# Transposing h itself for the router, with the token's norm applied in the bias operation

## The diff under test

TensorE transposes `h` and not `hn`. The gain `norm_moe` is multiplied into the router weights once by GpSimd, and the reciprocal root of each token is applied with the bias in one VectorE operation per tile, which reads the logits of even and odd tiles from two banks. VectorE's order in a turn is: logits of tile t-3, the sums of tile t, the copy of tile t-1, the normalised rows of tile t-1. `xg` is cleared ahead of the loop.

```diff
+            def hT_copy(u):
+                dve.wait_ge(h_tr, 2 * u + 2)
+                if u >= 2:
+                    dve.wait_ge(r_done, u - 1)
+                dve.tensor_copy(hT[:, u % 2, 4:8, :].rearrange("p k n -> p (k n)"), bank[5][:, :]).then_inc(hT_set, 1)
+
+            def normed_rows(t):
+                dve.wait_ge(h_rs, t + 1)
+                if t >= 2:
+                    dve.wait_ge(hn_stored[t % 2], 16 * (t // 2))
+                dve.scalar_tensor_tensor(hn[:, t % 2, :], h[:, t, :], ss_h[:, t:t + 1], g_moe[:], ALU.mult, ALU.mult).then_inc(hn_set, 1)
+
+            def logits(t):
+                dve.wait_ge(r_done, t + 1)
+                dve.wait_ge(h_rs, t + 1)
+                n = NG + NF
+                dve.scalar_tensor_tensor(lg[:, t, :], bank[6 + t % 2][:, t * n:(t + 1) * n], ss_h[:, t:t + 1], b_r[:], ALU.mult, ALU.add).then_inc(lg_set, 1)
+
+            dve.memset(xg[:].rearrange("p a n -> p (a n)"), 0.0).then_inc(xg_zero, 1)
+            dve.wait_ge(router_in, 64)
             for t in range(NT + 1):
+                if t >= 3:
+                    logits(t - 3)
                 if t < NT:
                     h_rows(NT + t)
                 if t:
-                    u = t - 1
-                    dve.wait_ge(h_tr, 2 * u + 2)
-                    if u >= 2:
-                        dve.wait_ge(r_done, u - 1)
-                    dve.tensor_copy(hT[:, u % 2, 4:8, :].rearrange("p k n -> p (k n)"), bank[5][:, :]).then_inc(hT_set, 1)
-                if t < NT:
-                    dve.wait_ge(h_rs, t + 1)
-                    if t >= 2:
-                        dve.wait_ge(hn_stored[t % 2], 16 * (t // 2))
-                        dve.wait_ge(h_tr, 2 * (t - 1))
-                    dve.scalar_tensor_tensor(hn[:, t % 2, :], h[:, t, :], ss_h[:, t:t + 1], g_moe[:], ALU.mult, ALU.mult).then_inc(hn_set, 1)
-            dve.memset(xg[:].rearrange("p a n -> p (a n)"), 0.0).then_inc(xg_zero, 1)
+                    hT_copy(t - 1)
+                    normed_rows(t - 1)
+            logits(NT - 2)
+            logits(NT - 1)
...
-            dve.wait_ge(r_done, NT)
-            dve.wait_ge(router_in, 64)
-            link(dve.tensor_tensor(lg[:], bank[6][:, 0:NT * (NG + NF)].rearrange("p (t n) -> p t n", n=NG + NF),
-                                   over_tiles(b_r[:], NG + NF), ALU.add))
+            dve.wait_ge(lg_set, NT)
...
+            pool.wait_ge(router_in, 64)
+            pool.tensor_tensor(w_r[:], w_r[:], g_route.unsqueeze(2).broadcast_to([P, KD, NG + NF]), ALU.mult).then_inc(router_set, 1)
...
-                def hn_T(u):
-                    pe.wait_ge(hn_set, u + 1)
+                def h_T(u):
+                    pe.wait_ge(h_set, NT + u + 1)
...
-                            last = pe.transpose(bank[4 + j][:, k * P:(k + 1) * P], hn[:, u % 2, d * P:(d + 1) * P], ident)
+                            last = pe.transpose(bank[4 + j][:, k * P:(k + 1) * P], h[:, u, d * P:(d + 1) * P], ident)
...
-                    pe.wait_ge(router_in, 64)
+                    pe.wait_ge(router_set, 1)
+                    if u >= 2:
+                        pe.wait_ge(lg_set, u - 1)
                     for k in range(KD):
-                        last = pe.matmul(bank[6][:, u * (NG + NF):(u + 1) * (NG + NF)], hT[:, u % 2, k, :], w_r[:, k, :],
+                        last = pe.matmul(bank[6 + u % 2][:, u * (NG + NF):(u + 1) * (NG + NF)], hT[:, u % 2, k, :], w_r[:, k, :],
```

More of the change, by code:

```diff
@@ L136, in build @@
         tri_ones = at("tri_ones", 2.6, [P, 2, P], bf16)
-        cols = at("cols", 3.7, [P, 20])
-        g_mix, g_merged, b_four = cols[:, 0:8], cols[:, 8:16], cols[:, 16:20]
+        cols = at("cols", 3.25, [P, 28])
+        g_mix, g_merged, b_four, g_route = cols[:, 0:8], cols[:, 8:16], cols[:, 16:20], cols[:, 20:28]
         half_neg = at("half_neg", 3.8, [P, 1])
@@ L210, in build @@
         hT = at("hT", 187, [P, 2, KD, P])
-        lg = at("lg", 80, [P, NT, NG + NF])
+        lg = at("lg", 184, [P, NT, NG + NF])
         c_d = at("c_d", 81.2, [P, NT, NG])
@@ L289, in build @@
         xr_loaded = [sem(f"xr_loaded{i}") for i in range(4)]
-        gmoe_in, router_in, filled = (sem(n) for n in ("gmoe_in", "router_in", "filled"))
+        gmoe_in, router_in, filled, router_set, lg_set = (sem(n) for n in ("gmoe_in", "router_in", "filled", "router_set", "lg_set"))
         h_sq, h_rs, hn_set, h_tr, hT_set, r_done = (sem(n) for n in ("h_sq", "h_rs", "hn_set", "h_tr", "hT_set", "r_done"))
@@ L723, in _ @@
                     act.wait_ge(h_set, NT + t + 1)
+                    if t:
+                        act.wait_ge(h_sq, t)
                     act.activation(junk_h[:], h[:, t, :], ACT.Square, accum_out=ss_h[:, t:t + 1]).then_inc(h_sq, 1)
@@ L1456, in _ @@
                 if n == 1 and t >= 1:
-                    hn_T(t - 1)
+                    h_T(t - 1)
                 if n == 1 and t >= 2:
@@ L1460, in _ @@
             route(NT - 2)
-            hn_T(NT - 1)
+            h_T(NT - 1)
             route(NT - 1)
@@ L1541 @@
     arrays["w_dn"] = np.ascontiguousarray(np.asarray(inputs["w_down"]).reshape(NF, 2, P, D).transpose(0, 2, 1, 3)).reshape(NF, P, 2 * D)
-    rows = [np.asarray(inputs[name]).reshape(-1, P) for name in ("norm_mix", "g_attn_out", "g_four_out", "b_four")]
+    rows = [np.asarray(inputs[name]).reshape(-1, P) for name in ("norm_mix", "g_attn_out", "g_four_out", "b_four", "norm_moe")]
     arrays["cols"] = np.ascontiguousarray(np.concatenate(rows, 0).T)
```

## The program it belongs to

```python
def rmsnorm(x, g):
    y = x * lax.rsqrt(jnp.mean(x * x, axis=-1, keepdims=True) + RMS_EPS)
    return y * g

# in reference(): T = 1024 tokens, D_MODEL = 1024
h = h + hybrid_mixer(...)                    # ends in merged @ w_out
hn = rmsnorm(h, norm_moe[layer])
h = h + hierarchical_moe(hn, ...)
# in hierarchical_moe(): 4 groups, 8 experts in each
coarse = (xt @ w_rc) + b_rc
fine = (xt @ w_rf) + b_rf
# top-1 group by coarse, top-2 experts by fine inside the group,
# then y += combine[:, e] * ((silu(xt @ w_gate[e]) * (xt @ w_up[e])) @ w_down[e])
```

## The kernel as it stood

| what | value |
|---|---|
| median of 3 runs | 866.09 us (863.75 to 866.35) |
| the profiled execution | 866.4 us, its span 864.2 us |
| TensorE busy | 765.3 us (89%) |
| VectorE busy | 475.4 us (55%) |
| ScalarE busy | 334.0 us (39%) |
| GpSimd busy | 276.3 us (32%) |
| TensorE's share of the chain that ended last | 86% |

### Its profile

One profiled execution on the slowest core, in us unless ns is written; L12 is line 12 of the kernel. 1 busy time (PEld: TensorE's weight loads), 2 busy tenths in 40 slices (PEclk: granted clock), 3 DMA queues, 4 the chain that ended last, 5 costly groups with the idle time before them and its releaser, 6 DMA issues.

```text
span 864.2 us, 10856 instructions
## 1 busy us (share of the span) xinstructions
PE 765.3 (89%) x3884; PEld 591.1 (68%) x3884; DVE 475.4 (55%) x664; ACT 334.0 (39%) x519; POOL 276.3 (32%) x274
## 2 busy tenths in 40 slices
PE   4999999999999998999992699999999999999500
PEld 3877888998677777888882477776667777667300
DVE  5337122211456565635447477677777767777177
ACT  5520000001356676412221455555554554554032
POOL 0000000000277864421012235444444544452146
PEclk9999999998999999999995699999999999999855
DMA  8813010219910101136229469999999999993195
GB/s 314 300 44 97 1 49 7 86 49 122 242 38 26 34 30 61 62 106 266 88 86 377 149 227 362 378 365 367 371 351 354 356 374 353 367 364 127 51 394 207
DMA packets 47744, 172.88 MB, mean 200 GB/s; under 512 B 11714, under 2 KB 22227, under 8 KB 39124
## 3 DMA queue, kind: packets, MB, share of 16 engines
q1 hardware_dynamic: 38484, 155.51, 50.0%
q0 software_dynamic: 9216, 16.80, 5.4%
HBM read 161.52 MB, written 27.54 MB: 219 GB/s over the span
## 4 chain that ended last, share of the span: by engine, by line
PE 86%; DVE 5%; DMA 3%; issue 2%; ACT 2%; POOL 0%; SPq 0%; POOLq 0%; ACTq 0%; DVEq 0%
PE bank L368 17%; PE bank L369 17%; PE bank L370 17%; PE bank L1523 13%; PE bank L1383 5%; PE bank L1485 3%; PE bank L1364 3%; PE bank L1356 2%; PE bank L1333 2%; PE bank L1452 1%; DVE fin L1126 1%; DMA y_pair<-y_rows 1%; PE bank L1306 1%; PE bank L1508 1%; PE bank L1444 1%
## 5 line engine op out<-in xcount | busy, mean ns | idle before, releaser
L1081 DVE TENSOR_TENSOR gu_lo<-gu_raw,gu_hi 128x2048 fp32r<-128x2048 f32 x64 | 146.2, 2287 | 53.3 <-ACT gu_hi L728 53.2
L1168 POOL TENSOR_TENSOR bm<-mask,bias_g 128x384 f32<-128x384 f32 x64 | 57.8, 929 | 210.3 <-DMA mask<-c_mask 180.1
L728 ACT ACTIVATE gu_hi<-gu_raw 128x2048 fp32r<-128x2048 f32 x64 | 122.3, 1914 | 0.0
L368 PE MATMUL bank<-gu_hi,xgT_hi 128*128 128x512 f32 x256 | 116.5, 455 | 4.0 <-DVE xgT_lo L1087 4.0
L1523 PE MATMUL bank<-dn_raw,hidT 128*128 128x512 f32 x256 | 115.2, 593 | 1.3 <-DVE y_sb L1095 1.3
L370 PE MATMUL bank<-gu_hi,xgT_lo 128*128 128x512 f32 x256 | 102.1, 399 | 0.0
L369 PE MATMUL bank<-gu_lo,xgT_hi 128*128 128x512 f32 x256 | 102.1, 399 | 0.0
L1216 POOL TENSOR_TENSOR idx_y<-slot_all,zero_i 128x1 uint32<-128x1 uint32 x32 | 59.2, 1849 | 83.7 <-DVE y_sb L1095 83.7
L1523 PEld LDWEIGHTS bank<-dn_raw,hidT 128*128 128x128 f32 x256 | 46.2, 190 | 47.5 <-issue 47.4
L368 PE MATMUL bank<-xT_hi,w_hi 128*128 128x512 f32 x160 | 64.2, 401 | 11.8 <-DVE w_lo L848 11.8
L369 PE MATMUL bank<-xT_lo,w_hi 128*128 128x512 f32 x160 | 63.3, 396 | 0.0
(11 more groups left out here) (210 smaller groups left out, 1435.0 us busy)
## 6 DMA issues: line engine op xcount, KB each, us to landing
gu_raw<-w_gu SPq DMA_DIRECT2D x32, 2048.0 KB, 14.4
dn_raw<-w_dn SPq DMA_DIRECT2D x32, 1024.0 KB, 8.9
y_pair<-y_rows SPq DMA_DIRECT2D x8, 1024.0 KB, 13.5
w_raw<-w_in SPq DMA_DIRECT2D x6, 1024.0 KB, 5.7
xT_raw<-xT SPq DMA_DIRECT2D x8, 512.0 KB, 8.7
x_in<-x SPq DMA_DIRECT2D x8, 512.0 KB, 12.4
vk<-v_rows SPq DMA_DIRECT2D x32, 128.0 KB, 16.3
wo_raw<-w_out SPq DMA_DIRECT2D x16, 256.0 KB, 2.9
```

Of the source, the lines that this page charges most:

```text
L368: pe.matmul(dst, hi, rhi, start=first, stop=False)
L728: act.activation(gu_hi[h_at][:, 4 * j:4 * j + 4, :], gu_raw[r][:, 4 * j:4 * j + 4, :], ACT.Copy).then_inc(gu_hi_set, 1)
L1081: dve.tensor_tensor(gu_lo[r][:, 4 * j:4 * j + 4, :], gu_raw[r][:, 4 * j:4 * j + 4, :], gu_hi[h_at][:, 4 * j:4 * j + 4, :].bitcast(f32), AL ...
L1168: pool.tensor_tensor(bm[:, m % 3, :].rearrange("p (r w) -> p r w", w=KC), mask[:, q, :].rearrange("p (r w) -> p r w", w=KC), view, ALU.sub ...
```

## Forecast, written ahead of the run

TensorE sets the pace, and only the last tile's chain to the gather counts. Terms 0.68 + 0.54 + 0.25 give 1.5 us; forecast 864.3 us against 866.09, the remainder without a term, range 861.8 to 866.4.

## On the chip

New time over old: 0.9977, so close to no change.

| | before | after |
|---|---|---|
| median | 865.37 us (20 runs, 863.57 to 873.42) | 863.20 us (20 runs, 860.69 to 865.03) |
| ratio of after to before, 95% interval | | 0.9977 (0.9968 to 0.9987) |
| mean granted clock of TensorE over the span, as a share of full speed | 0.943 (the traced run) | 0.945 (the traced run); 0.944 to 0.951 (20 runs) |

The change makes the kernel 0.23% faster, about 2.0 us. From the page of the kernel after: its span and TensorE's busy time.

The account below looks back on a forecast made before the run.

Parts of the forecast that it names:

- a gain of 1.5 us from the last tile: Last projection matmul to gather: 0.68 us earlier transposes, 0.54 faster transposes, 0.25 smaller bias operation, together 1.5 us.
- one-in-four case: Last tile's logits: clock stays high through them, 1.71 us for 3.61, gain 3.4 us; chance one in four.
- What holds the last transposes: Last tile: TensorE's own queue, not the normalised rows, holds the transposes, to 449.95; removes 0.68 us.
- The step: The prediction: change acts between last output-projection matmul and expert gather, gaining 1.5 us; faster 0.36, same 0.56, slower 0.08.
- The bias operation: Behind the last logits: it shrinks from 0.47 to about 0.2 us for one tile.
- The clock under the last logits: Last tile's logits stay at half clock, near 3.61 us; full clock (1.71) given one chance in four.
- The late store: Behind the last normalised rows: store and weight loads 2.2 us later, loads run to 475 and just miss the gather.
- Clearing the buffers ahead: Ahead of the loop over tiles: costs nothing, VectorE is idle there; the 1.76 us it took stood off the chain.
- The strongest way to the other side: At the gather: later weight loads hold up its packets by 3 to 4 us, time 868 us; slower 0.08.

## Looking back

### Why the prediction was right, and where one of its terms was mis-sized

The time forecast was 864.3 us and 863.2 was measured, 1.1 us below it and inside the range. Of the 1.1 us 0.7 is the starting point: the forecast stood on 866.09 us, the median of three runs, and 20 runs gave 865.37. Forecast was a gain of 1.5 us from the last tile, with 3.4 us as a one-in-four case; 864.3 is 1.8 us below 866.09, and no term is given for the 0.3 us between. Measured were 2.0 us in the first comparison (ratio 0.9977, 0.9968 to 0.9987) and, in a second one of the same kernel on another occasion, 0.9960 (0.9946 to 0.9973), about 3.5 us. Why the two differ isn't shown; a different share of executions with quick last logits (below) would do it.

**The main cause** is that TensorE no longer waits for the last tile's norm before it transposes that tile. Two versions of the changed kernel, both with the last normalised rows written ahead of VectorE's copy, differ in that wait alone: with it the kernel took 864.92 us (ratio 0.9998 to the kernel before, 0.9989 to 1.0007), without it 861.33 us (0.9958, 0.9944 to 0.9972). The changed kernel took 861.47 us and the kernel before 865.47 us on that chip. In the traces of the two versions the ranking starts 12.11 and 8.38 us behind the last projection matmul, so the 3.6 us between the times arise there.

**What holds the last transposes: right.** The step said that they would follow TensorE's own logits, 4.29 us behind the last projection matmul. They began after 4.37 us in both traces; before, it was 4.97. They also ran at full clock, as the step said: the first four took 0.48 us, and from their start to the start of the logits it was 1.73 us where it had been 2.24. In the trace with slow logits the ranking started 1.41 us earlier behind the last projection matmul, for 1.5 in the sum.

**The bias operation: right.** The step gave it 0.2 us for 0.47. It takes 0.25 us, and with it and the wait put back the kernel was no faster than before (ratio 0.9998).

**The clock under the last logits: the term that was mis-sized.** The step kept the last logits "near 3.61" at half clock and gave the full clock one chance in four, as an event beside the change. It is tied to the change, and a large part of what the change brings. The logits took 3.51 us in one trace of the changed kernel and 1.96 in the other, and 1.96 in two variants without the wait (the rows ahead of the copy; the buffers cleared late); in the two traces of the kernel before and in the one with the wait put back they took 3.6 us every time. With the wait kept but the idle microsecond filled by eight useless transposes, the logits took 1.96 us and the kernel 863.07 us (ratio 0.9967 against 0.9998 without the filling). In both, the last transposes begin 5.41 us behind the last projection matmul, 1.04 us later than in the changed kernel, so the fill took nothing off the wait. The ranking still started 2.5 us earlier with it (9.58 for 12.11). So the idle time costs less by its length, 1.03 us, than by the granted clock, which falls from 1.00 to 0.50 within it when nothing fills it. The page "TensorE: Matmul & The Clock Gate" of the Trainium skill, in "What's actually happening", says that the rate granted depends on how busy the engine has lately been; the traces agree, in that the fall came sooner with the idle time (5.4 to 5.6 us behind the last projection matmul in three traces) than without it (6.2 to 9.5 us in five). More than that isn't shown: TensorE also idles 0.83 us ahead of the last logits in every trace, also where they ran at full clock, and in the first trace of the changed kernel the clock fell just behind that. The forecast should have tied the clock to the wait, and put a good part of the 1.6 us between quick and slow logits into the sum.

**The late store: right for slow logits, wrong for quick ones.** The step said that the weight loads, 2.2 us later, would just miss the gather. With the logits at half clock the gather landed 23.09 us behind the first reduction for 22.89 before, 0.2 us lost. With quick logits the gather meets the loads (DMA share 1.05 and 0.94 in the two halves of its time) and landed after 24.10 us, 1.2 us lost; writing the rows ahead of the copy brought that back to 22.93. All of the 1.2 us passes ahead of the gather's first packet, which comes 5.1 us behind its issue, where the loads end, and 3.9 us behind it in the seven other traces of both kernels and the variants; from there it takes 2.7 us with either order. The page "DMA: Bandwidth & Descriptors" of the Trainium skill, in "Queues, rings and completion order", says that a DMA engine takes turns between its queues packet by packet. This trace does not show such turns: from the issue at 470.15 up to 475.2 us only packets of the loads' queue are recorded, and those of the gather from then on. Why its packets come so late isn't shown. By the times alone this loss can't be told from zero (861.47 against 861.33 us).

**Clearing the buffers ahead: said to cost and bring nothing, as the clearing was off the chain; so it was only at half clock.** With quick logits and the clearing back in its old place, the first reduction of the ranking came 9.58 us behind the last projection matmul for 8.37 with the clearing ahead. The times do not settle it.

**The strongest way to the other side**, later weight loads that hold up the gather by 3 to 4 us (868 us), did not come: the most seen was 1.2 us.

What stays open: in the first experts the clock falls once more in six of eight traces and not in the two of the changed kernel; this is worth about 2 us; of the 3.6 us between the spans of the first two traces it is 2.3. Whether the change has a part in that isn't shown: with the rows written ahead of the copy the logits start at the same distance and the fall is there, yet that kernel is as fast by its times (861.33 against 861.47 us).

### What to carry to other kernels

A wait of TensorE in a stretch of small matmuls should be priced by what it does to the granted clock behind it, and not by its length alone: compare the same group of matmuls (here the logits of one tile) at either clock, and look at which level they run after waits of different length. If the wait can't be taken out, a few useless transposes in it may do much of the same (here ratio 0.9967, against 0.9960 without the wait and 0.9998 with it). And when one engine's chain gets shorter, check which operations had only fitted beside it because it was long: here the clearing and the store's place in VectorE's order.

### What the runs showed of the hardware that was not expected

- Eight transposes whose output nobody reads, 0.90 us of TensorE's time, put into an idle 1.03 us, made the kernel 0.3% faster (ratio to the kernel before 0.9967 for 0.9998; the two ran on different chips).
- The clock fell 5.6 us behind the last projection matmul in both traces of the kernel before (at 451.3 and 450.3), 5.4 us behind it with the wait put back, and 6.2 to 9.5 us behind it in the five traces without that idle time or with it filled. The spread within the changed kernel alone is 6.2 to 9.0 us, so one trace can't show which it will be.
- A second fall comes in the first experts. A microsecond in it with the wait put back, and the same microsecond in the kernel after:

```profile
495.00:496.00 1.00, 1.00 (x4) 0.77 (x3) 0.10 (x1) 1.00 (x1) 0.00 (x0) 0.50 0.99 426
```

```profile
495.00:496.00 1.00, 1.00 (x6) 0.75 (x6) 0.24 (x1) 0.73 (x1) 0.00 (x0) 1.00 0.84 360
```

  From the gather's landing to the first down matmul it takes 22.5 to 23.4 us with that fall and 20.9 without. What brings it about was not tried.
- GpSimd's tiny operation on the sums of squares took 0.57 us in the kernel after, where VectorE wrote normalised rows beside it (from 447.92 to 449.19; the operation began at 448.68), and 0.19 us in the kernel before, where VectorE was idle (at 448.43).
- The gather's first packet came 3.9 us behind its issue in seven traces; in the eighth, with weight loads still filling the DMA engines, after 5.1 us, where the loads ended.
